# Fixed PSUM banks in the expert layers, the gather ahead of the up product, its copies on ScalarE

## The diff under test

In the expert loop, the gate product takes bank 4, the up product, the turned rows and the places take bank 5, the down product banks 6 and 7, and the gathered blocks and ada steps take turns in banks 6, 7 and 4. The ada step and the gather now stand between the scatter and the up product, on all three engines. ACT makes all copies of gathered blocks. The slot weights of a group share a bank and a semaphore step with the places of a unit; the places of unit 0 are made ahead of the loop.

```diff
--- before.py
+++ after.py
@@ -635,10 +635,10 @@
                         transposes(b, [(j * P, src[:, t, (k + j) * P:(k + j + 1) * P]) for j in range(4)], *key, t, k)
                         frees(b, counter, *key, t, k)
 
-            def ada_step(v, h):
+            def ada_step(v, h, b=None):
                 w = whole(take(("ada", v, h), cols_of(A["w_ada"], v * D + h * 256, 256), False))
                 pe.wait_ge(scalar.sem, scalar.at("csil"))
-                b = next_bank("ada", v, h)
+                b = next_bank("ada", v, h) if b is None else bank(b, "ada", v, h)
                 for k in range(KD):
                     last = eng.matmul(banks[b][:, 0:256], CSIL[:, k:k + 1].broadcast_to([P, P]), w[:, k, :],
                                       start=k == 0, stop=k == KD - 1)
@@ -646,10 +646,10 @@
                 frees(b, vector, "ada", v, h)
                 taken()
 
-            def ada_more(n=1):
+            def ada_more(n=1, b=None):
                 for _ in range(n):
                     if ada_rest:
-                        ada_step(*ada_rest.pop(0))
+                        ada_step(*ada_rest.pop(0), b)
 
             def project_heads(w, c0, src, *key, units_=range(4), split=True, on=None):
                 for s in units_:
@@ -843,10 +843,19 @@
                     .then_inc(sums.sem, sums.up(*key, "places"))
                 frees(b, vector, *key, "load")
 
+
+
+                GATE_BANK, UP_BANK, DOWN_BANKS, POOL = 4, 5, (6, 7), (6, 7, 4)
+                pool_turn = [0]
+
+                def pool_bank():
+                    pool_turn[0] += 1
+                    return POOL[pool_turn[0] % 3]
+
                 def gather(g, ks):
 
                     for k in ks:
-                        b = next_bank(*key, "in", g, k)
+                        b = bank(pool_bank(), *key, "in", g, k)
                         pe.wait_ge(vector.sem, vector.at(*key, "one_hot", g))
                         o = banks[b][:, :].rearrange("p (a i s) -> p i a s", a=4, i=2)
                         for i, part in enumerate((MO.HR.hi, MO.HR.lo)):
@@ -854,29 +863,27 @@
                                 last = eng.matmul(o[:, i, :, :], part[:, t, k * P:(k + 1) * P],
                                                   MO.S[:, t, :], start=t == 0, stop=t == TT - 1)
                         last.then_inc(sums.sem, sums.up(*key, "in", g, k))
-                        frees(b, vector if k % 2 else scalar, *key, "in", g, k)
-
-                def slot_weights(g):
-
-                    b = next_bank(*key, "weight", g)
-                    pe.wait_ge(vector.sem, vector.at(*key, "comb"))
-                    for i, (r, at, n, _) in enumerate(GROUPS[g]):
-                        for t in range(TT):
-                            last = mm(banks[b][0:64 * n, i:i + 1],
-                                      MO.S[:, t, 64 * at:64 * (at + n)].bitcast(F32), MO.comb[:, t, r:r + 1],
-                                      t == 0, t == TT - 1)
-                    last.then_inc(sums.sem, sums.up(*key, "weight", g))
-                    frees(b, vector, *key, "weight", g)
-
-                def places(u):
-
-                    r = UNITS[u][1]
-                    b = next_bank(*key, "place", u)
+                        frees(b, scalar, *key, "in", g, k)
+
+                def places(u, g=None):
+
+
+                    b = bank(UP_BANK, *key, "place", u)
                     pe.wait_ge(vector.sem, vector.at(*key, "ranks"))
                     for t in range(TT):
+                        r = UNITS[u][1]
                         last = mm(banks[b][:, t * P:(t + 1) * P], MO.place[:, t, r:r + 1].broadcast_to([P, P]), ident,
                                   True, True)
+                    if g is not None:
+                        pe.wait_ge(vector.sem, vector.at(*key, "comb"))
+                        for i, (r, at, n, _) in enumerate(GROUPS[g]):
+                            for t in range(TT):
+                                last = mm(banks[b][0:64 * n, T + i:T + i + 1],
+                                          MO.S[:, t, 64 * at:64 * (at + n)].bitcast(F32), MO.comb[:, t, r:r + 1],
+                                          t == 0, t == TT - 1)
                     last.then_inc(sums.sem, sums.up(*key, "place", u))
+                    if g is not None:
+                        sums.named(*key, "weight", g)
                     frees(b, vector, *key, "place", u)
 
                 def weights(name, u, j):
@@ -893,9 +900,8 @@
 
                 def up(name, u):
                     g, r, at, n, _ = UNITS[u]
-                    b = next_bank(*key, name, u)
-                    pe.wait_ge(scalar.sem, scalar.at(*key, "in", g, KD - 2))
-                    pe.wait_ge(vector.sem, vector.at(*key, "in", g, KD - 1))
+                    b = bank(GATE_BANK if name == "gate" else UP_BANK, *key, name, u)
+                    pe.wait_ge(scalar.sem, scalar.at(*key, "in", g, KD - 1))
                     for j in range(2):
                         unit = weights(name, u, j)
                         for k in range(4):
@@ -916,14 +922,14 @@
                 def turn(u):
                     n = 64 * UNITS[u][3]
                     pe.wait_ge(vector.sem, vector.at(*key, "up", u))
-                    b = next_bank(*key, "turned", u)
+                    b = bank(UP_BANK, *key, "turned", u)
                     transposes(b, [(j * n, MO.SIL[u % 2][0:n, j * P:(j + 1) * P]) for j in range(4)],
                                *key, "turned", u)
                     frees(b, vector, *key, "hid", u)
 
                 def down(u):
                     n = UNITS[u][3]
-                    bs = [next_bank(*key, "out", u, h) for h in range(2)]
+                    bs = [bank(DOWN_BANKS[h], *key, "out", u, h) for h in range(2)]
                     pe.wait_ge(vector.sem, vector.at(*key, "hid", u))
                     for c in range(4):
                         if c % 2 == 0:
@@ -963,7 +969,7 @@
                         last.then_inc(sums.sem, sums.up(*key, "scattered", u))
 
                 gather(0, range(KD))
-                slot_weights(0)
+                places(0, 0)
                 for u in range(-1, NU):
                     if u + 1 < NU:
                         up("gate", u + 1)
@@ -973,20 +979,18 @@
                         turn(u)
                     if u >= 1:
                         scatter(u - 1)
+                    if layer == 0 and 0 <= u < 12:
+                        ada_more(b=pool_bank())
+                    g, ks, last_turn = gather_turns(u)
+                    gather(g, ks)
                     if u + 1 < NU:
                         up("up", u + 1)
                     if u == NU - 2:
                         sums.named(*key, "last_up")
-                    g, ks, last_turn = gather_turns(u)
-                    gather(g, ks)
                     if u >= 0:
                         down(u)
-                    if last_turn:
-                        slot_weights(g)
-                    if u + 1 < NU:
-                        places(u + 1)
-                    if layer == 0 and 0 <= u < 12:
-                        ada_more()
+                    if 0 <= u < NU - 1:
+                        places(u + 1, g if last_turn else None)
                 scatter(NU - 1)
                 residual_banks("ln%d" % (2 * layer + 1))
                 sums.named("end", "moe", layer)
@@ -1583,7 +1587,7 @@
                                    *key, "back", t, k)
 
                 def gather(g, ks):
-                    for k in ks[::2]:
+                    for k in ks:
                         sc.wait_ge(sums.sem, sums.at(*key, "in", g, k))
                         copies(layer, g, k, copy)
                         scalar.named(*key, "in", g, k)
@@ -1624,18 +1628,20 @@
                             copy(MO.HIDS[:, :, 0, :], turned, *key, "hid_high", u)
                         else:
                             split_high(MO.HID, turned, *key, "hid_high", u)
+                    if u + 1 < NU and n_up == 64:
+                        sc.wait_ge(vector.sem, vector.at(*key, "gate", u + 1))
+                        act(sil, sil, ACT.Silu, *key, "gate", u + 1)
+                    if layer == 0 and 0 <= u < 12:
+                        ada_more()
+                    if g is not None:
+                        gather(g, ks)
                     if u + 1 < NU:
-                        if n_up == 64:
-                            sc.wait_ge(vector.sem, vector.at(*key, "gate", u + 1))
-                            act(sil, sil, ACT.Silu, *key, "gate", u + 1)
                         for j in range(2):
                             high_ahead((*key, "up", u + 1, j))
                         if n_up == 64:
                             sc.wait_ge(sums.sem, sums.at(*key, "up", u + 1))
                             copy(MO.SIL[u % 2][0:64, :], banks[bank_of(*key, "up", u + 1)][64:P, :],
                                  *key, "up_low", u + 1)
```

(25 more changed lines are left out.)

## The computation

```python
y = moe_ffn(h, moe_w_router, moe_b_router, moe_w_gate[layer], moe_w_up[layer], moe_w_down[layer])
# 16 experts in 4 groups, each token goes to 2 experts of one group
# per expert: (silu(x @ w_gate[e]) * (x @ w_up[e])) @ w_down[e],  D = 1024, hidden 512
# weighted by the router's normalised probability and added up per token
```

## Where the time went without the edit

| | |
|---|---|
| median of 3 runs | 3540.01 us (3538.49 to 3540.75) |
| profiled execution, its time | 3539.4 us |
| profiled execution, its span | 3537.6 us |
| granted clock of PE over the span | 0.915 |
| PE busy | 2988.3 us (84%) |
| DVE busy | 2192.4 us (62%) |
| ACT busy | 1529.6 us (43%) |
| gather matmuls (line 854) | 512, the first at 488.4 us, the last at 1692.0 us |
| scatter matmuls (line 957) | 304, the first at 546.9 us, the last at 1741.8 us |

### Its profile

The page is one execution under the profiler, slowest core; times in us unless marked ns, Lnnn a source line. Parts: engine busy times, 40 slices in busy tenths (PEclk is TensorE's granted clock), DMA queues, the critical chain, the costliest instruction groups (busy, mean ns, idle before and its releaser), DMA issues.

```text
span 3537.6 us, 41378 instructions
## 1 busy us (share of the span) xinstructions
PE 2988.3 (84%) x16192; PEld 2506.6 (71%) x16192; DVE 2192.4 (62%) x3324; ACT 1529.6 (43%) x2153; POOL 133.8 (4%) x175
## 2 busy tenths in 40 slices
PE   7888979988867778888679998899936778997998
PEld 6666667777656666776568987778923368996897
DVE  2233077777763477878755764547679944776576
ACT  0111035656622256666535555545520024553454
POOL 1000000000000000000000000000015400000000
PEclk9899989999988889999889998999967889998999
DMA  8444457887742257778543553244511143554353
GB/s 272 146 140 131 143 191 262 294 288 274 273 155 96 83 214 263 276 245 285 192 156 129 191 185 107 96 131 167 193 59 33 59 140 108 185 181 141 120 191 108
DMA packets 373491, 610.31 MB, mean 173 GB/s; under 512 B 9616, under 2 KB 232864, under 8 KB 373168
## 3 DMA queue, kind: packets, MB, share of 16 engines
q1 hardware_dynamic: 367328, 585.14, 48.6%
q0 software_dynamic: 5968, 22.53, 1.8%
HBM read 606.58 MB, written 1.05 MB: 172 GB/s over the span
## 4 chain that ended last, share of the span: by engine, by line
PE 70%; DVE 18%; issue 5%; ACT 5%; DMA 2%; POOL 0%; DVEq 0%; ACTq 0%; SPq 0%; POOLq 0%
PE bank L575 15%; PE bank L572 15%; PE bank L573 15%; PE bank L574 15%; DVE ARENA L1983 5%; PE bank L643 5%; DVE parts L1970 3%; DVE ARENA_R L1995 2%; ACT parts L1434 2%; DVE ARENA L1995 1%; PE bank L580 1%; ACT ARENA L1442 1%; PE bank L891 1%; PE bank L957 1%; PE bank L854 1%
## 5 line engine op out<-in xcount | busy, mean ns | idle before, releaser
L1970 DVE TENSOR_TENSOR parts<-ring,parts 128x1024 fp32r<-128x1024 f32 x896 | 1051.1, 1219 | 313.2 <-ACT parts L1434 312.3
L1434 ACT CAST parts<-ring 128x1024 fp32r<-128x1024 f32 x896 | 890.8, 1045 | 245.8 <-PE bank L574 191.9
L572 PE MATMUL bank<-ARENA_R,parts 128*128 128x256 f32 x2112 | 600.2, 284 | 49.0 <-DVE ARENA_R L1995 24.2
L574 PE MATMUL bank<-ARENA_R,parts 128*128 128x256 f32 x2112 | 597.8, 283 | 0.0
L573 PE MATMUL bank<-ARENA_R,parts 128*128 128x256 f32 x2112 | 597.7, 283 | 0.0
L572 PE MATMUL bank<-parts,ARENA_R 128*128 128x512 f32 x1184 | 488.1, 412 | 66.5 <-issue 30.0
L573 PE MATMUL bank<-parts,ARENA_R 128*128 128x512 f32 x1184 | 480.7, 406 | 0.0
L574 PE MATMUL bank<-parts,ARENA_R 128*128 128x512 f32 x1184 | 480.0, 405 | 0.0
L572 PEld LDWEIGHTS bank<-ARENA_R,parts 128*128 128x128 f32 x2112 | 406.2, 192 | 54.5 <-DVE ARENA_R L1995 27.2
L573 PEld LDWEIGHTS bank<-ARENA_R,parts 128*128 128x128 f32 x2112 | 406.1, 192 | 1.7
L574 PEld LDWEIGHTS bank<-ARENA_R,parts 128*128 128x128 f32 x2112 | 405.7, 192 | 0.0
(11 more groups left out here) (168 smaller groups left out, 3272.9 us busy)
## 6 DMA issues: line engine op xcount, KB each, us to landing
ring<-in_ffn_w_up SPq DMA_DIRECT2D x88, 1024.0 KB, 5.2
ring<-in_moe_w_gate SPq DMA_DIRECT2D x76, 1024.0 KB, 5.8
ring<-in_moe_w_up SPq DMA_DIRECT2D x76, 1024.0 KB, 7.0
ring<-in_moe_w_down SPq DMA_DIRECT2D x76, 1024.0 KB, 5.0
ring<-in_w_ada SPq DMA_DIRECT2D x56, 1024.0 KB, 5.3
ring<-in_ffn_w_down SPq DMA_DIRECT2D x44, 1024.0 KB, 4.9
ring<-in_xa_wkv SPq DMA_DIRECT2D x32, 1024.0 KB, 5.7
ring<-in_a_w_in SPq DMA_DIRECT2D x16, 1024.0 KB, 5.6
```

The costliest lines, as they stand in the source:

```text
L572: eng.matmul(o, l.hi, r.hi, start=start, stop=False)
L574: return eng.matmul(o, l.lo, r.hi, start=False, stop=stop)
L1434: eng.copy(parts_of(n, i)[0], halves_of(in_ring(n), n)[i]).then_inc(hi.sem, 1)
L1970: eng.tensor_tensor(low, halves_of(in_ring(n), n)[i], high.bitcast(F32), ALU.subtract) \
```

## Timing with the edit

Change in run time: -1.2%.

| | before | after |
|---|---|---|
| median | 3539.39 us | 3497.36 us (3494.43 to 3498.45, 4 runs) |
| ratio | | 0.988, 95% interval 0.9863 to 0.9897 |
| span of the profiled execution | 3537.6 us | 3495.5 us |
| granted clock over the span | 0.915 | 0.923 |
| expert loop of layer 0, first to last scatter start | 546.9 to 973.9: 427.0 us | 546.0 to 956.9: 410.9 us |

The kernel is 42.0 us faster. The two loops give 16.1 + 25.0 = 41.1 us of the 42.1 us by which the span fell; what lies between them is about as long as before (354.9 and 354.1 us). The loop of layer 1 starts at 1328.8 us of the span and not at about 1400 us, as said above; the rows read for the forecast, from 1400 us on, leave out its first 70 us.

A forecast was written before the change was run, and what follows sets the result against it. The prediction took the expert loops as near TensorE's bound (busy 356.2 of 400 us), with gain only from its idle time. 3540 - 46.5 us of waits + 12 us given back = 3505.5, rounded to 3506 us, range 3478 to 3538.

The forecast's parts named there:

- the waits of the down product go: Expert loops: the down product no longer waits for VectorE's copy of a gathered block, saving 13.0 + 10.6 us.
- the gather finds banks read long ago: Expert loops: the gather, now behind the scatter, no longer waits for the up product's bank, saving 12.6 + 10.3 us.
- 12 us are given back: Losses: 5 us at the layers' first gathers, 7 us over both loops in short waits for VectorE's low parts.
- ACT has room for them: Expert loops: ScalarE, busy 249.2 of 400 us, can take VectorE's copies of gathered blocks at 0.39 us each.
- The first gather: Each layer's first gather, eight blocks, runs at ScalarE's 0.78 us a block instead of on two engines: 2.5 us lost.
- 46.5 less 7: Expert loops: 46.5 us of gather and down product waits leave the path, 7 us of waits for low parts come.
- 5 us as lost: Both layers' first gathers together, slower with all copies on ScalarE: about 2.5 us a layer.
- The way to slower that was named: Waits for low parts and ada reads, 1.5 us or more in nearly every unit, give 3555 us; slower 0.10.
- The rival cause: Theory B, from the experiments: the gain is VectorE's relief from copies, since its low parts feed TensorE; no chance given.

## Looking back

### Why the prediction came out at the right time, and which of its steps did not hold

**The outcome and its main cause.** The change took the kernel from 3539.4 to 3497.4 us; 3506 us were forecast. The main cause is the order: with the gather and the ada step ahead of the up product and nothing else changed, the kernel took 3472.65 us, 67.4 us less. What it removes is the down product's wait for a PSUM bank, 61.7 us in the two expert loops. Before, a gather of two to four blocks stood right ahead of the down product. The rotation of four banks then gave the down product either a bank just gathered into, whose block VectorE copied only after two low parts of 1.2 us each, or, behind a gather of fewer blocks, the bank of the up product that VectorE had still to read. With the new order the up product, 24 matmuls of 0.23 us for a 128-slot unit, lies between the gather and the down product. The rest of the change, put on top (fixed banks, all copies on ScalarE, slot weights together with the places), cost 24.7 us of that gain.

**Step "the waits of the down product go": right in kind, much too small.** The forecast took 23.6 us, the waits listed as "issue" at one line. Over both whole loops they were 34.2 us, with those of the 64-slot units, and the down product also waited 27.5 us for the reader of the up product's bank (6.0 + 3.9 us in layer 0, 13.7 + 3.9 us in layer 1), which the forecast left out. All 61.7 us are gone after the change, and with the order alone too. The two rows that show it, both from before, layer 1's loop:

```profile
PE bank L572 <- DVE RT L1995: 13.7, 3, 4.8
PE bank L572 <- issue: 13.0, 6, 2.4
```

That "issue" means VectorE's copy was shown by moving only the copies to ScalarE in the old order: 3501.65 us, and no "issue" wait left in the loops, while the waits for the reader of the up product stayed at 27.9 us.

**Step "the gather finds banks read long ago": wrong.** The forecast took 22.9 us. The gather waited 26.3 us in both loops before and 24.5 us after. It no longer waits for the up product's reader, but it now takes bank 4, the gate product's, whose reader in a 64-slot unit is VectorE (3.5 + 8.5 us), and being earlier it meets its one-hot matrix unfinished (1.3 + 6.3 us) and a bank that VectorE still reads for an ada step (3.8 us). Layer 1's loop after the change, where line 863 is the gather:

```profile
PE bank L863 <- DVE RT L1987: 8.5, 5, 2.4
PE bank L863 <- DVE ARENA_R L1987: 6.3, 5, 2.0
```

**Step "12 us are given back": too small.** Waits of products for low parts rose from 14.8 to 37.7 us, by 22.9 us where 7 were forecast. They were expected in the 64-slot units; 19.0 of the 37.7 us stand at products of 128-slot units, which had no such row before. Most of it comes with the order: with the order alone these waits were 38.4 us, and with the whole change but the copies split between VectorE and ScalarE 28.8 us. A smaller part, 8.9 us, is then ScalarE's: it makes eight copies (3.37 us) before the high parts that VectorE needs, and VectorE's waits for high parts came to 73.4 us in the loops, against 15.8 us with the copies split again. Splitting them brought 11.7 us (3485.63 us). The forecast had "ACT has room for them" from its busy share; it has room on average, not at that moment. The shared bank 5 gave a wait of 4.6 us in each layer that was not foreseen. The first gather, for which 2.5 us a layer were forecast, cost less: from its start to the first product with weights it is 10.40 us instead of 9.24 in layer 0 and 10.41 instead of 8.71 in layer 1.

**What the sum had not counted at all: the clock.** PE's busy time in the loops fell by 10.5 us for the same work (725.7 to 715.2 us), with the granted clock up from 0.95 and 0.93 to 0.98. In the kernel before, some stalls are followed by matmuls at the lower of the two levels. PE was busy without a pause from 640 to 656 us, at a clock of 1.00; after a gather and a stall of 2.03 us it fell to 0.50 from 661.5 to 664.5 us:

```profile
640.00:656.00 16.00, 16.00 (x73) 13.20 (x73) 11.79 (x17) 9.37 (x11) 0.00 (x0) 1.00 0.75 270
661.50:664.50 3.00, 3.00 (x9) 2.32 (x8) 2.30 (x3) 1.04 (x1) 0.00 (x0) 0.50 0.95 328
```

From the start of one 512-column matmul to the next it is 0.43 us there, at 1.2 GHz, against 0.23 us at 2.4 GHz. Not every stall does this: after one of 2.05 us that ended at 635.4 us the clock was 1.00 up to 643.5 us. With the fixed banks alone, where PE idles 198.4 us in the loops, the clock there is 0.89 and 0.90 and the busy time 782.0 us. The Trainium skill, page "TensorE: Matmul & The Clock Gate", section "What's actually happening", names these two states, 1.2 GHz cold and 2.4 GHz warm; the two distances, 0.43 and 0.23 us, agree with it.

**How the errors met.** Idle time in the loops: 61.7 us gone at the down product and 1.8 at the gather, 22.9 back at the low parts and 9.2 at the turned rows, the rest small: net 30.6 us, against 39.5 forecast for the loops (46.5 less 7). With the 10.5 us of busy time it makes 41.1 us. Outside the loops, where the forecast took 5 us as lost, 1.0 us was gained. That the time came out within 9 us of the forecast is in good part luck: one term was far too small, one brought almost nothing, one was three times as large, and the clock was not in the sum.

**The way to slower that was named**, waits for low parts and for the ada reads of 1.5 us or more in nearly every unit, came true in part: 37.7 us of waits for low parts in 38 units, about 1 us a unit, 22.9 us of them new, and 3.8 us for ada reads. The 61.7 us at the down product outweighed it.

**The rival cause, that VectorE is relieved of its copies and feeds low parts sooner, is refuted.** With its copies back in the changed kernel VectorE was busy 653.7 us in the loops instead of 617.5, and the kernel was 11.7 us faster. With only the copies moved, in the kernel before, the waits for low parts rose, from 14.8 to 20.5 us.

**The banks.** In no pairing did fixed banks gain time. Alone they cost 156.1 us (of which about 35 us are waits between slot weights and places, which the change avoids by putting the two together); in the changed kernel 5.8 us (3491.54 us with rotation), with intervals that overlap. The Trainium skill, page "Perfetto Trace Analysis", section "Matmuls", advises that independent matmul groups rotate through different banks so that reading one overlaps the next group's matmuls; these runs agree, 3540 us with rotation against 3696 us without. What stays open is the cause of the 13 us between the order alone and the order with fixed banks and the slot weights put together with the places, copies split in both (3472.65 and 3485.63 us): in the loops PE idles only 2.9 us more (73.8 against 70.9), and 8.2 us are busy time (716.0 against 707.8). Nor was putting the slot weights together with the places tried by itself.

### What to carry to other kernels

When an engine's reader of PSUM stands in order behind other work, ask which product needs that bank next and how much matmul work lies between; moving a small product to where a long one follows can be worth more than faster or moved copies. Two parts of a change that cure the same wait do not add: test each alone, since here one part alone beat the whole change by 24.7 us. Before giving an engine work on the ground of its average busy share, look what it would be doing at that moment and who waits for it.

### What the runs showed of the hardware that was not expected

- Fewer stalls went with a higher clock: 30.6 us less idle time in the loops came with 10.5 us less busy time for the same work of PE, and in the kernel with fixed banks alone 84.1 us more idle time (198.4 against 114.3) came with 56.3 us more busy time (782.0 against 725.7).
- A wait listed as "issue" with no releaser was a wait for a PSUM bank: 34.2 us in the loops, gone when the gathered blocks were all copied by ScalarE, and gone too when the gather was moved ahead of the up product.
